# A two-layer hybrid decoder trunk: GpSimd takes the remainder of a mixer weight unit in four operations of 512 columns

**Profiler page.** How to read it: one execution, slowest core, us unless ns; L and a number is a source line. 1 busy time by engine, 2 the same in 40 slices (tenths; PEclk the granted TensorE clock), 3 DMA queues, 4 the chain that set the end, 5 groups by cost and what they waited for, 6 DMA issues and landing times. The chain is left out here.

```text
span 1585.0 us, 18786 instructions
## 1 busy us (share of the span) xinstructions
PE 1414.6 (89%) x7456; PEld 1136.0 (72%) x7456; DVE 1170.3 (74%) x1292; ACT 792.4 (50%) x738; POOL 228.6 (14%) x190
## 2 busy tenths in 40 slices
PE   1897789998689999999988868899976999999998
PEld 1776677786589977766568757777865999776664
DVE  7598368884468879889857954788646765888886
ACT  3466434343354346667646553543424433566764
POOL 2644231110001100000016632011000000000000
PEclk9898999998799999999989989999987999999999
DMA  9633257981167879899955321688604655899994
GB/s 345 210 106 107 65 181 265 307 284 43 55 226 296 321 246 342 310 325 368 343 162 182 120 97 55 211 284 307 231 1 166 225 194 186 283 338 348 356 354 179
DMA packets 174744, 357.44 MB, mean 226 GB/s; under 512 B 12284, under 2 KB 18672, under 8 KB 173632
## 3 DMA queue, kind: packets, MB, share of 16 engines
q1 hardware_dynamic: 161856, 310.91, 56.7%
q0 software_dynamic: 12800, 45.32, 8.1%
HBM read 355.16 MB, written 1.05 MB: 225 GB/s over the span
## 5 line engine op out<-in xcount | busy, mean ns | idle before, releaser
L1519 DVE TENSOR_TENSOR w_low<-ring,w_high_qk_score 128x2048 fp32r<-128x2048 f32 x84 | 192.4, 2291 | 97.7 <-ACT w_high_qk_score L1077 63.7
L606 PE MATMUL bank<-h_high,w_low 128*128 128x256 f32 x864 | 245.9, 285 | 0.0
L1519 DVE TENSOR_TENSOR w_low<-ring,w_high_xbc_sc 128x2048 fp32r<-128x2048 f32 x82 | 187.9, 2292 | 74.8 <-ACT w_high_xbc_sc L1077 45.3
L1519 DVE TENSOR_TENSOR w_low<-ring,w_high_zu 128x2048 fp32r<-128x2048 f32 x82 | 187.7, 2288 | 19.9 <-ACT w_high_zu L1077 10.2
L605 PE MATMUL bank<-w_low,h_high 128*128 128x512 f32 (+2 forms) x480 | 186.3, 388 | 0.0
L1077 ACT ACTIVATE w_high_xbc_sc<-ring 128x2048 fp32r<-128x2048 f32 x64 | 122.8, 1918 | 95.3 <-PE bank L606 95.3
L606 PEld LDWEIGHTS bank<-h_high,w_low 128*128 128x128 f32 x864 | 166.2, 192 | 0.0
L1077 ACT ACTIVATE w_high_qk_score<-ring 128x2048 fp32r<-128x2048 f32 x64 | 122.7, 1918 | 79.6 <-PE bank L606 79.4
L1077 ACT ACTIVATE w_high_zu<-ring 128x2048 fp32r<-128x2048 f32 x64 | 122.5, 1913 | 71.3 <-PE bank L606 71.3
L605 PE MATMUL bank<-w_low,rows_high 128*128 128x512 f32 (+2 forms) x384 | 150.9, 393 | 0.0
L542 POOL TENSOR_TENSOR w_low<-ring,early_high 128x2048 fp32r<-128x2048 f32 (+1 forms) x28 | 125.4, 4492 | 94.2 <-ACT early_high L1085 94.2
(11 more groups left out here) (444 smaller groups left out, 3576.5 us busy)
## 6 DMA issues: line engine op xcount, KB each, us to landing
ring<-in_w_in SPq DMA_DIRECT2D x64, 1024.0 KB, 5.1
ring<-in_exp_w_gate SPq DMA_DIRECT2D x64, 1024.0 KB, 5.5
ring<-in_exp_w_up SPq DMA_DIRECT2D x64, 1024.0 KB, 5.9
ring<-in_exp_w_down SPq DMA_DIRECT2D x64, 1024.0 KB, 5.1
ada_buf<-in_ada_w POOLq DMA_DIRECT2D x40, 512.0 KB, 6.4
PT<-in_ada_w POOLq DMA_DIRECT2D x40, 512.0 KB, 6.7
ring<-in_w_branch SPq DMA_DIRECT2D x12, 1024.0 KB, 5.3
ring<-in_w_out SPq DMA_DIRECT2D x8, 1024.0 KB, 6.6
```

The lines of the kernel that those rows point to most:

```text
L606: return mm(out_, ll, rh, start=False, stop=stop, skip_group_check=True)
L1519: V.tensor_tensor(w_low[:, slot, :, cols], ring[:, slot, :, cols], high[:, :, cols], ALU.subtract).then_inc(w_split, 1)
```

**Timings so far.**

- time, median of 3 runs: 1589.67 us (1587.05 to 1593.85)
- the profiled execution: 1586.69 us, span 1585.0 us
- PE busy (matmul): 1414.6 us, 89%
- DVE busy: 1170.3 us, 74%
- ACT busy: 792.4 us, 50%
- POOL busy: 228.6 us, 14%
- L542 on POOL: x28 with early_high 125.4 us, mean 4492 ns, and x6 with sc_high
- mean granted TensorE clock: 0.952

**Computes.**

```python
for l in range(DEPTH):                      # DEPTH 2, SEQ 256, D_MODEL 1024
    mod = c_act @ ada_w[l] + ada_b[l]
    shift1, scale1, gate1, shift2, scale2, gate2 = jnp.split(mod, 6, axis=-1)
    h = rms_norm(x, norm1_g[l]) * (1.0 + scale1[:, None, :]) + shift1[:, None, :]
    x = x + gate1[:, None, :] * hybrid_mixer(h, ...)
    h = rms_norm(x, norm2_g[l]) * (1.0 + scale2[:, None, :]) + shift2[:, None, :]
    x = x + gate2[:, None, :] * grouped_moe(h, ...)     # 16 experts, top 2 of one group

def hybrid_mixer(h, ...):
    proj = h @ w_in                         # one projection, split for four mixers and their gates
    # A: per query the 64 keys with the highest index score, then softmax attention, rotary
    # B: short gated convolution;  C: causal 128x128 spatial gating;  D: Mamba-2 scan
    merged = sum(sigmoid(gates[:, :, i]) * (branches[i] @ w_branch[i]) for i in range(4))
    return merged @ w_out
```

**Patch.** The loop of GpSimd over the units 3 to 19 wrote the remainder of a unit with one subtraction over 4 x 512 columns per partition. Now it issues four subtractions of 512 columns (304 in unit 3, whose unit is narrower), one for each of the four k-slices, and the last of them signals w_split_pool. The semaphore's count, the wait ahead of the unit and the data are the same.

```diff
                 for n in range(HIGHS, GATE0):
                     cols = columns_of(n)
                     pool.wait_ge(w_rounded, l * UNITS_L + n + 1)
-                    nc.gpsimd.tensor_tensor(w_low[:, n % RING, :, cols], ring[:, n % RING, :, cols],
-                                            mixer_high[n][:, :, cols], ALU.subtract).then_inc(w_split_pool, 1)
+                    for k in range(HK):
+                        part = nc.gpsimd.tensor_tensor(w_low[:, n % RING, k, cols], ring[:, n % RING, k, cols],
+                                                       mixer_high[n][:, k, cols], ALU.subtract)
+                    part.then_inc(w_split_pool, 1)
```

**Effect.** The edit hardly moved the run time (-0.44%).

The changed kernel takes 1585.96 us (median of 20 runs, 1580.9 to 1590.37); the kernel before, run beside it, 1592.92 us (20 runs, 1586.95 to 1596.4). The ratio is 0.9956 with a 95% interval of 0.9946 to 0.9967: 0.44% faster, about 7 us. The runs of one kernel lie within 10 us, and the two profiled executions are only 2.9 us apart (1586.69 and 1583.78 us). The prediction was 1564 us and a range of 1552 to 1582 us.

A forecast was written before the change was run, and what follows sets the result against it. TensorE was taken to bound the kernel, held back by VectorE in each mixer stage, and VectorE by GpSimd. Gains of 13 us a layer in two layers, 26 us off 1589.7, gave about 1564 us, range 1552 to 1582 us.

The forecast's parts named there:

- The mechanism of the stand: VectorE operations stand until GpSimd's running subtraction ends, one entering at each boundary; four pieces make it 1.2 to 1.4 us, not 4.6.
- the sum of 13 us a layer: VectorE's gain: 3 to 4 us at the index rotary, about 5 us at 90 us, 4 to 5 us at mask and convolution.
- The last term: At the mask and the convolution, which stand once each, VectorE gains 4 to 5 us a layer.
- TensorE would gain nearly all of it: In each mixer stage, VectorE's 13 us lies within TensorE's 16.8 us of waits (3.3 + 3.0 + 10.5), so nearly all arrives.
- Index rotary: In and behind the index rotary of each layer, VectorE gains 3 to 4 us.
- Rotary of q and k: At 90 us, where two operations stand 4.7 us each, VectorE gains about 5 us; four operations still pass one by one.
- Index scores: No VectorE gain listed there; 3.0 us of TensorE's wait, for the relu of the index scores, was said to hang on VectorE.
- Mask and convolution: Between index scores and logits, VectorE gains 4 to 5 us a layer, as mask and convolution stand once each.
- The other side: GpSimd loses the port at each boundary, units grow over 2 us, TensorE waits for remainders: 1600 us; slower by over 0.5%: 0.04.
- The estimate of 0.2 us fixed for each operation: GpSimd's subtraction costs 2.2 ns a column plus 0.2 us fixed, so four operations make a unit 0.6 us longer.

**Why the prediction was right in direction and nearly four times too large.**

**The mechanism of the stand was right.** The prediction said that an operation of VectorE stands still while a subtraction of GpSimd runs, that one gets in at each boundary, and that with four shorter subtractions a held operation stands 1.2 to 1.4 us and not 4.6. The trace after shows mostly 1.2 to 1.45 us, and the kernel is faster: 1585.96 us against 1592.92 us, a ratio of 0.9956 (0.9946 to 0.9967). The forecast was 1564 us, 26 us less; 7 came. The Trainium skill, page "SBUF — State Buffer", section "SBUF: two separate sides", states that VectorE and GpSimd share one pair of SBUF ports as an exclusive lock, held for a whole instruction, which an instruction of VectorE needs when it has two SBUF inputs or runs in a 2-port mode. The traces agree: additions and multiplications stood 4.6 us, a multiply-add with both inputs in SBUF stood 4.52 us in place of an addition, and the search for maxima beside a subtraction kept its 0.62 us for two.

**The step that failed is the sum of 13 us a layer that VectorE was to gain.** It was 3 to 4 us at the index rotary, 5 us at the rotary of q and k, nothing at the index scores and 4 to 5 us at the mask and the convolution. Measured in the first layer: 3.3 us, 2.0 us, 3.6 us lost, and 0.9 us, together 2.6. The last term took the operations there to "stand once each", each for a shorter time, and the ones behind them to run free. But VectorE has dozens of short operations in a row, and the next of them meets the next piece. While the pieces follow on each other, such operations of VectorE get on only at the boundaries, and what a boundary lets through is one operation of 0.1 to 0.5 us. With GpSimd's subtractions cut to 32 columns a unit (and the remainder left out of the products), VectorE was busy 1086.0 us, so 84.3 us of its 1170.3 us before were standing. Kernels with two pieces a unit leave 82.5 us of that, with four 69.1, with eight 62.8. The change removed 15.2 us of 84.3, or 18%, about 7.6 us a layer; over the 102 boundaries that it added (34 units, three each) that is 0.15 us for each. From the mask to the logits VectorE stands nearly as long as before: the stretch took 27.0 us before (119.86 to 146.83), 26.1 us after (118.14 to 144.25), and 13.2 us with hardly any subtraction (110.99 to 124.15, the end of the last operation ahead of the logits). Forecast were 4 to 5 us less there; 0.9 came.

**Part of even this did not arrive.** The second step that failed is that TensorE would gain nearly all of it. Between the index rotary and the logits of the first layer VectorE waits 7.0 us for ScalarE after the change (2.9 us at the norm, 2.9 us in the scores, 1.3 us for the evacuation of q and k) and waited 2.2 us before (1.7 and 0.5). So of 7.6 us by which it worked less, 4.8 turned into waiting, and the stage is 2.8 us shorter; it begins 0.2 us later, and the logits come 2.6 us sooner.

**The main cause of the measured outcome** is thus this: GpSimd still holds up VectorE for nearly as long (69.1 us of 84.3), and VectorE sets when TensorE gets the mixer's logits. From the first index rotary to the first logits the two layers took 84.7 and 85.8 us before and 81.9 and 81.8 after, 6.8 us less in all, where 26 were forecast and 7 were measured. With GpSimd's subtractions cut to 32 columns a unit the two stages took 65.2 and 65.1 us, 40.2 us less, and the kernel 1550.43 us, a ratio of 0.975. Outside the two stages the profiled executions before and after differ by 3.9 us the other way; the runs of one kernel lie within 10 us, and no run shows whether that is more than this scatter.

**Point by point, in the first layer.**

- Index rotary, forecast 3 to 4 us: the norm of q and k began 3.3 us sooner. Right. It could hardly have been more: VectorE then waits for ScalarE (2.9 us against 1.7), and with hardly any subtraction the norm begins only 0.8 us sooner still, after a wait of 4.7 us (82.42 against 83.21 us).
- Rotary of q and k, forecast 5 us: 2.0 us. Before, two of six operations stood, 4.7 us each, and four ran free; after, all six stand about 1.35 us, 8.0 us in place of 10.4. The prediction did count four that pass one by one, but left out the two that had run free and now stand.
- Index scores, forecast nothing: 3.6 us lost. From 95.61 us until the top 64 begins at 106.64 us they take 11.0 us, against 7.4 (100.95 to 108.36). The windows show a part of it. First the kernel before, then the changed one, in the stretch where TensorE makes the products of the scores (us, busy time and count of PE, PEld, DVE, ACT and POOL, granted TensorE clock, DMA share, GB/s):

```profile
98.00:101.00 3.00, 0.03 (x1) 0.03 (x1) 2.52 (x4) 0.47 (x2) 1.73 (x1) 1.00 0.91 285
101.00:104.00 3.00, 2.88 (x8) 1.32 (x8) 2.75 (x8) 1.55 (x4) 0.00 (x0) 1.00 0.17 64
```

```profile
98.00:101.00 3.00, 2.77 (x4) 1.18 (x5) 1.85 (x6) 1.16 (x3) 0.00 (x0) 0.50 0.00 0
101.00:104.00 3.00, 3.00 (x6) 1.15 (x4) 1.94 (x4) 0.85 (x2) 0.00 (x0) 0.57 0.00 0
```

  TensorE stood idle for 4.5 us between 92.6 and 98.2 us, ahead of them (3.04 and 1.47), and makes them at a granted clock of 0.50 and then 0.57, that is wholly and then mostly at 1.2 GHz. The kernel before stood idle for 3 us ahead of them and had 1.00, which is 2.4 GHz. VectorE waits 2.4 us for ScalarE's relus of them (1.02 + 0.70 + 0.69). The other 1.3 us are GpSimd's last pieces (0.82 against 0.35 us, 3.56 against 2.68 us). No run took the clock away by itself, so its share is read from the trace and not shown by experiment.
- Mask and convolution, forecast 4 to 5 us: 4.9 us won up to the end of the convolution, but 4.0 us of it paid back behind. The subtraction that fell in the convolution before (one of its operations stood 4.77 us, where it runs in 0.48) now falls on the short operations on dt, and four of them stand 1.0 to 1.2 us: about the same 4 us, at another place. With this one unit's subtraction cut to a few columns in the changed kernel, the logits came 4.1 us sooner still and the time fell to 1574.76 us, a ratio of 0.9889 (0.9859 to 0.9918). The forecast had overlooked that the same subtraction would meet what comes next.

**The rotaries carry little of the gain.** With only the eight units of the rotaries in four pieces, VectorE was busy 13.0 us less, yet the first logits came only 1.5 us sooner and the time was 1589.15 us, a ratio of 0.9992 (0.9975 to 1.0008). Busy time freed ahead of a wait for another engine becomes waiting.

**The other side, which the prediction named as its strongest risk,** was that GpSimd's units grow and TensorE waits for remainders. It is real but small with four pieces: a unit grew from 4.6 to 5.2 us, and TensorE waited for it 2.9 us in both layers. With eight pieces it waited 5.1 us, and the ratio was 0.9976 (0.9958 to 0.9993). That interval overlaps the one of four pieces (0.9946 to 0.9967), so that eight are worse than four is likely and not shown.

**What to carry to other kernels.**

When one engine stands behind another's instructions, cutting those into pieces shortens each stand but not the time for which the resource is taken; the gain is only the length of the operations that get in at the boundaries, so sum the standing time over a run of operations and not for one. Ask what the moved work will meet next: here one unit's subtraction moved from the convolution onto a row of tiny operations and held VectorE for about 4 us in either place. And look at the longest operation of a group, not only the mean: of 18 operations with a mean of 0.65 us most took 0.48 us and one 4.77 us.

**What the runs showed of the hardware.**

- While GpSimd subtracts piece after piece, one waiting operation of VectorE got in at each boundary, at times a second one of 0.16 us right behind it: in the index rotary a held operation took one piece's length, 4.6, 2.4, 1.3 or 0.76 us with one, two, four or eight pieces.
- It goes the other way too: one piece of GpSimd took 2.55 us in place of 1.29. It began at 76.47 us, while VectorE's product of 1280 columns, itself held for 1.1 us, was still running (75.31 to 77.87).
- A multiply-add with both inputs in SBUF stands like an addition (4.52 us for 16 columns beside a whole subtraction); the search for maxima does not (0.62 us for two with and without one).
- GpSimd's operations of 512 columns took 1.29 us at the median and whole ones 4.6 us, so three more operations cost a unit about 0.6 us; eight of 256 columns 0.76 us each, or 6.1 us a unit. The estimate of 0.2 us fixed for each operation held.
